# Fourier stage: scaling of w_out moved from VectorE to ScalarE and GpSimd, four loads in flight, another order of table loads, and six weight copies in a later stage

## What was changed

The scaling leaves VectorE: ScalarE multiplies the eight first row blocks in place by the norm weight, after its copies of groups 3 to 10, and GpSimd multiplies all twelve by the gate into bf16, after it has issued its copies. There are four buffers for loads (placed over `wab`, which is dead by then) and four for stores. SyncE loads four row blocks at once; it issues the table of block kb + 2 as soon as block kb is multiplied and before that block's stores of the result; the stores of `w_out` rows come in blocks 1 to 3, four at a time. The Fourier stage issues 4 copies of expert weights instead of 10, the backward scan 4 as before, and the forward scan 16 instead of 10.

```diff
--- before.py
+++ after.py
@@ -222,6 +222,7 @@
                     wdt = sb("wdt", [128, KC, 32], BF16)
                     abc = sb("abc", [128, 32])
                 with region():
+                    wab_at = -(-nc.sbuf_base // 32) * 32
                     wab = sb("wab", [128, KC, 2, 512], BF16)
                     pe_t = sb("pe_t", [128, HN, 512], BF16)
                     qo_t = sb("qo_t", [128, HN, 512], BF16)
@@ -234,8 +235,8 @@
                         qsb = [sb("qsb%d" % i, [128, 512]) for i in range(2)]
                         fourA = [sb("fourA%d" % i, [128, 4, 514], BF16) for i in range(2)]
                         fourB = [sb("fourB%d" % i, [128, 4, 512], BF16) for i in range(2)]
-                        wof = [sb("wof%d" % i, [128, D]) for i in range(2)]
-                        wob = [sb("wob%d" % i, [128, D], BF16) for i in range(2)]
+                        wob = [sb("wob%d" % i, [128, D], BF16) for i in range(4)]
+                    wof = [nc.alloc_sbuf_tensor_at("sb_wof%d" % i, [128, D], F32, offset=wab_at + i * 4096) for i in range(4)]
                 tabs = [nc.alloc_sbuf_tensor_at("sb_tabs%d" % i, [128, HN, 2, 512], BF16, offset=uT_at + i * HN * 2048) for i in range(2)]
             with region():
                 xq = [sb("xq%d" % i, [128, 8, 4, 128], BF16) for i in range(2)]
@@ -593,7 +594,7 @@
                 cast_list.append((dst[ex * 128:(ex + 1) * 128, :], src.rearrange("e p k f -> e p (k f)")[ex]))
 
 
-        C_FOUR, C_PH0, C_PH1, N_PH1 = 24, 34, 38, 10
+        C_FOUR, C_PH0, C_PH1, N_PH1 = 24, 28, 32, 16
         C_OUT = C_PH1 + N_PH1
         C_ROUTE = 58
 
@@ -783,38 +784,39 @@
         d_fA = [sem3("d_fA%d" % i) for i in range(2)]
         s_fold, s_pmm, s_ppa, s_ppv, s_mid, s_mida = sem3("s_fold"), sem3("s_pmm"), sem3("s_ppa"), sem3("s_ppv"), sem3("s_mid"), sem3("s_mida")
         s_dmm, s_dq, s_dout, s_top = sem3("s_dmm"), sem3("s_dq"), sem3("s_dout"), sem3("s_top")
-        d_wof = [sem3("d_wof%d" % i) for i in range(2)]
-        d_wob = [sem3("d_wob%d" % i) for i in range(2)]
-        s_wob, d_wzs = sem3("s_wob"), sem("d_wzs")
+        d_wof = [sem3("d_wof%d" % i) for i in range(4)]
+        d_wob = [sem3("d_wob%d" % i) for i in range(4)]
+        s_wsc, s_wob, d_wzs = sem3("s_wsc"), sem3("s_wob"), sem("d_wzs")
 
         def four_sp(sp):
             sp.dma_start(out=wab[:, :, :, :], in_=wab_s[:, :, :, :]).then_inc(d_ab, 16)
             sp.dma_start(out=alt[:, :], in_=alt_d[:, :]).then_inc(d_ab, 16)
 
             def load_wo(k):
-                if k >= 2:
-                    sp.wait_ge(s_wob, k - 1)
-                sp.dma_start(out=wof[k % 2][:, :], in_=w_out_v[:, k, :]).then_inc(d_wof[k % 2], 16)
+                if k >= 4:
+                    sp.wait_ge(s_wob, k - 3)
+                sp.dma_start(out=wof[k % 4][:, :], in_=w_out_v[:, k, :]).then_inc(d_wof[k % 4], 16)
 
             def store_wo(k):
                 sp.wait_ge(s_wob, k + 1)
-                sp.dma_start(out=wout_s[:, k, :], in_=wob[k % 2][:, :]).then_inc(d_wob[k % 2], 16)
+                sp.dma_start(out=wout_s[:, k, :], in_=wob[k % 4][:, :]).then_inc(d_wob[k % 4], 16)
 
             sp.wait_ge(s_fold, 8)
             sp.wait_ge(s_mid, 1)
             for kb in range(2):
                 sp.dma_start(out=tabs[kb][:, :, :, :], in_=dft_d[kb]).then_inc(d_tab[kb], 16)
             sp.wait_ge(s_pmm, 2 * HN)
-            for k in range(2):
+            for k in range(4):
                 load_wo(k)
             for kb in range(4):
-                for k in range(3 * kb, 3 * kb + 3):
-                    store_wo(k)
-                    if k + 2 < 12:
-                        load_wo(k + 2)
-                if kb >= 1 and kb < 3:
-                    sp.wait_ge(s_dmm, 4 * kb)
-                    sp.dma_start(out=tabs[(kb + 1) % 2][:, :, :, :], in_=dft_d[kb + 1]).then_inc(d_tab[(kb + 1) % 2], 16)
+                if kb >= 1:
+                    for k in range(4 * kb - 4, 4 * kb):
+                        store_wo(k)
+                        if k + 4 < 12:
+                            load_wo(k + 4)
+                if kb < 2:
+                    sp.wait_ge(s_dmm, 4 * kb + 4)
+                    sp.dma_start(out=tabs[kb][:, :, :, :], in_=dft_d[kb + 2]).then_inc(d_tab[kb], 16)
                 sp.wait_ge(s_dout, 8 * kb + 8)
                 na = 512
                 if kb == 3:
@@ -826,13 +828,22 @@
                 sp.dma_start(out=four_v[:, :, b0:b0 + nb], in_=fourB[kb % 2][:, :, 0:nb]).then_inc(d_fA[kb % 2], 16)
             for i in range(2):
                 sp.wait_ge(d_fA[i], 64)
-                sp.wait_ge(d_wob[i], 16 * 6)
+            for i in range(4):
+                sp.wait_ge(d_wob[i], 16 * 3)
 
         def four_pool(pool):
             for s in conv_sems:
                 pool.sem_clear(s)
             pool.dma_start(out=wz_s[:, :, :], in_=w_in_v[:, :, 0:1024]).then_inc(d_wzs, 16)
             cast_weights(pool, C_FOUR, C_PH0)
+            for k in range(12):
+                if k < 8:
+                    pool.wait_ge(s_wsc, k + 1)
+                else:
+                    pool.wait_ge(d_wof[k % 4], 16 * (k // 4 + 1))
+                if k >= 4:
+                    pool.wait_ge(d_wob[k % 4], 16 * (k // 4))
+                pool.tensor_tensor(out=wob[k % 4][:, :], in0=wof[k % 4][:, :], in1=g12[:, 0, :], op=ALU.mult).then_inc(s_wob, 1)
 
         def four_pe(pe):
             pe.wait_ge(d_ab, 32)
@@ -884,6 +895,10 @@
                 if n >= 2:
                     act.wait_ge(s_dout, 2 * (n - 2) + 2)
                 act.copy(out=qsb[n % 2][:, :], in_=banks[2 * (n % 3) + 1][:, :]).then_inc(s_dq, 1)
+                k = n - 3
+                if 0 <= k < 8:
+                    act.wait_ge(d_wof[k % 4], 16 * (k // 4 + 1))
+                    act.activation(out=wof[k % 4][:, :], in_=wof[k % 4][:, :], func=AF.Copy, scale=pp[:, PP_SN + k:PP_SN + k + 1]).then_inc(s_wsc, 1)
 
         def four_dve(dve):
             lo, hi = TC, TC + T
@@ -907,16 +922,7 @@
             for i in range(12, HN):
                 dve.wait_ge(s_pmm, 2 * i + 2)
                 dve.tensor_copy(out=qo_t[:, i, :], in_=banks[2 * (i % 3) + 1][:, :]).then_inc(s_ppv, 1)
-            def gated_w(k):
-                dve.wait_ge(d_wof[k % 2], 16 * (k // 2 + 1))
-                if k >= 2:
-                    dve.wait_ge(d_wob[k % 2], 16 * (k // 2))
-                dve.scalar_tensor_tensor(out=wob[k % 2][:, :], in0=wof[k % 2][:, :], scalar=pp[:, PP_SN + k:PP_SN + k + 1] if k < 8 else 1.0,
-                                         in1=g12[:, 0, :], op0=ALU.mult, op1=ALU.mult).then_inc(s_wob, 1)
-
             for n in range(16):
-                if n % 4 < 3:
-                    gated_w(3 * (n // 4) + n % 4)
                 kb, g, par = n // 4, n % 4, (n // 4) % 2
                 bp = banks[2 * (n % 3)]
                 dve.wait_ge(s_dq, n + 1)
```

## The computation

```python
def ssd_mixer(z, xbc, ...):
    ...
    return rmsnorm(y, norm_w), h_f, h_b

def fourier_mixer(f, w_four):
    b, l = f.shape[0], f.shape[1]
    fg = f.reshape(b, l, FOURIER_GROUPS, FOURIER_CH).astype(jnp.float32)
    spec = jnp.fft.fft2(fg, axes=(1, 3), norm='ortho').real.astype(f.dtype)
    return jnp.einsum('blgc,gcd->blgd', spec, w_four).reshape(b, l, D_FOURIER)

def reference(...):
    ...
        z_l, xbc_l, dt_l, f_l = split_proj(prj_l)
    ...
        mix_l = jnp.concatenate([y_l, fourier_mixer(f_l, w_four[layer])], axis=-1) @ w_out[layer]
        x = x + g1 * mix_l
    ...
        x = x + g2 * hier_moe(modulate(rmsnorm(x, norm2[layer]), sh2, sc2), w_rg[layer], b_rg[layer],
                              w_re[layer], b_re[layer], w_eg[layer], w_eu[layer], w_ed[layer])
    return rmsnorm(x, final_norm)
```

## Where the time went without the edit

| what | value |
|---|---|
| time, median of 3 runs | 2973.96 us (2963.51 to 2974.13) |
| profiled execution's own time | 2990.35 us |
| span of its slowest core (core 3) | 2988.7 us |
| spans of the 8 cores | 2896.4 to 2988.7 us |
| busy, share of the span | PE 67%, DVE 48%, ACT 39%, POOL 34% |
| from 640 us to 940 us: software queue (GpSimd's copies) | 2480 packets, 12.58 MB, 30.9% of 16 engines' time |
| from 740 to 780 us: PE busy, granted clock, DMA share | 28.93 of 40 us, 0.83, 0.98 |
| from 780 to 820 us: the same | 28.63 of 40 us, 0.87, 1.00 |
| from 820 to 860 us: the same | 24.04 of 40 us, 0.84, 0.88 |
| from 1070 to 1400 us (forward scan): PE, DVE, ACT busy, DMA share | 234.34, 252.36, 280.59 of 330 us, 0.57 |

### Profiler output for the unedited kernel

One profiled execution on the slowest core, in us unless ns is written; L12 is line 12 of the kernel. 1 busy time (PEld: TensorE's weight loads), 2 busy tenths in 40 slices (PEclk: granted clock), 3 DMA queues, 4 the chain that ended last, 5 costly groups with the idle time before them and its releaser, 6 DMA issues.

```text
span 2988.7 us, 38508 instructions; the slowest of 8 cores (2896.4 to 2988.7 us)
## 1 busy us (share of the span) xinstructions
PE 2002.7 (67%) x11654; PEld 1046.5 (35%) x11654; DVE 1420.8 (48%) x1631; ACT 1151.4 (39%) x1962; POOL 1006.4 (34%) x746
## 2 busy tenths in 40 slices
PE   5563988756676567777498898326688888888100
PEld 1223444423233434444255555113334333334000
DVE  1123699994024557778134434552232332323457
ACT  2332555531002578888265665101122222222122
POOL 1224000000004546666355454123355555554000
PEclk9777999888887889999799999658899999999655
DMA  8446665968973856544878675879999876684798
GB/s 263 154 167 202 103 135 121 183 120 160 185 231 119 224 169 185 176 137 133 259 205 229 198 227 152 130 186 260 227 229 259 241 175 166 153 233 121 244 329 355
DMA packets 220460, 578.63 MB, mean 194 GB/s; under 512 B 38620, under 2 KB 116956, under 8 KB 198504
## 3 DMA queue, kind: packets, MB, share of 16 engines
q0 software_dynamic: 68800, 242.40, 38.4%
q1 hardware_dynamic: 151464, 333.76, 34.5%
HBM read 801.26 MB, written 226.76 MB: 344 GB/s over the span
## 4 chain that ended last, share of the span: by engine, by line
PE 30%; DMA 20%; DVE 19%; issue 15%; another core or an unknown queue 6%; ACT 5%; POOL 2%; SPq 1%; DVEq 1%; ACTq 0%; POOLq 0%
PE ps_bank L1902 6%; DVE sb_acc L777 6%; DMA out<-sb_of 5%; PE ps_bank L1493 3%; DMA sb_wof<-w_out 3%; DVE sb_mt L1366 3%; DMA sb_Wgu<-wgu,sb_widx 2%; PE ps_bank L661 2%; PE ps_bank L462 2%; PE ps_bank L850 2%; PE ps_bank L1921 2%; DMA sb_xt<-x 2%; DMA sb_bq<-tok_s 2%; DMA sb_Wd<-w_ed,sb_widx 2%
## 5 line engine op out<-in xcount | busy, mean ns | idle before, releaser
L1902 PE MATMUL ps_bank<-sb_Wgu,sb_hTx 128*128 128x512 bf16 x1536 | 379.3, 404 | 38.2 <-DMA sb_Wgu<-wgu,sb_widx 32.3
L777 DVE SCALAR_TENSOR_TENSOR sb_acc<-sb_pre,sb_cpar,sb_acc 128x4356 f32<-128x4356 bf16 x64 | 304.3, 4755 | 7.1 <-DVE sb_acc L777 0.5
L661 PE MATMUL ps_bank<-sb_uT,sb_wcb 128*128 128x512 bf16 (+1 forms) x1152 | 263.4, 386 | 7.6 <-ACT sb_pre L711 7.6
L1976 DVE TENSOR_TENSOR sb_actb<-ps_bank,sb_sgb 128x512 bf16<-128x512 f32 x96 | 66.4, 692 | 377.5 <-PE ps_bank L1902 195.7
L1902 PEld LDWEIGHTS ps_bank<-sb_Wgu,sb_hTx 128*128 128x128 bf16 x1536 | 151.8, 103 | 232.0 <-issue 91.5
L1940 ACT COPY sb_hTx<-ps_bank 128x512 bf16<-128x512 bf16 x96 | 56.2, 585 | 377.4 <-remote 228.3
L1921 PE MATMUL ps_bank<-sb_Wd,sb_actT 128*128 128x512 bf16 x768 | 185.2, 385 | 10.7 <-DMA sb_Wd<-w_ed,sb_widx 9.2
L1366 DVE TENSOR_TENSOR sb_mt<-ps_bank,sb_eb 128x1024 bf16<-128x1024 f32 x128 | 156.1, 1220 | 62.0 <-ACT sb_eb L1297 56.0
L1820 POOL DMA_INDIRECT sb_Wgu<-wgu,sb_widx x96 | 98.7, 1028 | 209.7 <-PE ps_bank L1902 97.7
L1967 DVE TENSOR_TENSOR sb_yblk<-ps_bank,sb_g 128x512 f32<-128x512 f32 x192 | 123.4, 684 | 84.0 <-DMA bc_s<-sb_post 44.2
L661 PEld LDWEIGHTS ps_bank<-sb_uT,sb_wcb 128*128 128x128 bf16 x1152 | 114.8, 102 | 126.9 <-issue 27.7
(11 more groups left out here) (278 smaller groups left out, 4096.7 us busy)
## 6 DMA issues: line engine op xcount, KB each, us to landing
sb_xt<-x SPq DMA_DIRECT2D x64, 512.0 KB, 5.6
wgu<-w_eg POOLq DMA_DIRECT2D x32, 1024.0 KB, 24.0
wgu<-w_eu POOLq DMA_DIRECT2D x32, 1024.0 KB, 11.5
sb_wm<-w_mod SPq DMA_DIRECT2D x12, 2048.0 KB
sb_tabs<-dft_tab SPq DMA_DIRECT2D x4, 4096.0 KB, 26.1
sb_xq<-tok_s SPq DMA_DIRECT2D x16, 1024.0 KB, 8.1
y_s<-sb_yout SPq DMA_DIRECT2D x32, 512.0 KB, 4.4
sb_yt<-y_s SPq DMA_DIRECT2D x32, 512.0 KB, 7.7
```

Of the source, the lines that this page charges most:

```text
L661: mm = pe.matmul(psA[g % 4][:, 0:n], lhsT=wb[:, kc, j * 128:(j + 1) * 128], rhs=uT[:, kc, tok0:tok0 + n], start=(kc == 0), stop=(kc == KC ...
L777: dve.scalar_tensor_tensor(out=ab[:, :], in0=pb[:, tap:tap + CL], scalar=cpar[:, cc, tap:tap + 1], in1=ab[:, :], op0=ALU.mult, op1=ALU.add ...
L1902: mm = pe.matmul(dst[:, :], lhsT=hTb[t % 2][:, kc, :], rhs=Wgu[t % NSTR][:, off + kc * 512:off + (kc + 1) * 512], start=(kc == 0), stop=(k ...
```

## Forecast, written ahead of the run

TensorE was taken to bound the stretch at 117.3 us; savings of 21.1 us (VectorE), 20 us (tables) and 8 us (clock) gave 49 us, less 3 us charged, net 46 us: 2928 us, range 2908 to 2952.

## Measured

The edit saved 1.5% of the run time.

| | before | changed |
|---|---|---|
| median time of 10 runs each | 2976.92 us | 2943.04 us |
| lowest run | 2952.81 us | 2903.66 us |
| ratio, with 95% interval | | 0.9845 (0.979 to 0.9899) |
| span of core 3 in the profiled execution | 2988.7 us | 2909.4 us |
| projection's last matmul to last block matmul, core 3 | 174.1 us | 118.2 us |

The account below looks back on a forecast made before the run.

Parts of the forecast that it names:

- The bound and the size of the stretch: From projection's end to last block matmul, TensorE should set the pace: 117.3 of 174 us needed, 56.7 us lost.
- The 21.1 us that TensorE waited for VectorE: In the Fourier stage, TensorE's waits for VectorE, stuck scaling w_out behind loads; all 21.1 us go when scaling leaves VectorE.
- The tables: In the Fourier stage, tables no longer stand behind w_out stores in SyncE's order: 20 of 25.1 us of waits saved.
- The lower clock: Fourier stage matmuls run at the lower clock after waits; with fewer waits, 8 of 10.5 us go.
- What the copies cost later: Six copies return in the forward scan, DMA share 0.57 to about 0.7; 3 us charged for later loads and busier GpSimd.
- The way to the other side: ScalarE's in-order wait for w_out rows delays its copies, extra copies delay forward-scan loads: about 2990 us; chance slower 0.03.
- The sum: Whole kernel: 49 us saved on the path, less 3 us charged, net 46 us faster.

## Afterwards

### Why the time was right and its causes were not

**What made the kernel faster.** In the Fourier stage the DMA engines were full, and six of ten copies of expert weights moved out of it. From 780 to 820 us the DMA share fell from 1.00 to 0.57. The kernel before with only these six copies moved had its stretch from the end of the projection to the last block matmul cut from 170.6 to 133.6 us: 37 of the 51 us that the whole change saves there. The other 14 us come from asking for tables ahead of the `w_out` stores: with that order added and nothing else, the stretch took 118.2 us, and the whole change takes 119.5 us. How the 51 us are shared out depends on which part is taken first: with everything changed but the copies the stretch took 151.6 us, 19 us less than before, and moving the copies then brought the remaining 32 us. From either side the copies are the larger part.

**The bound and the size of the stretch.** The prediction said that TensorE should set the pace in this stretch, needs 117.3 us, and loses 56.7 us on core 3. Right: the changed kernel takes 118.2 us on that core.

**The 21.1 us that TensorE waited for VectorE.** The prediction counted them as saved because the scaling of `w_out` left VectorE. The size was right, and the cause was not the one that counts. With VectorE doing all of the scaling in the otherwise changed kernel, behind its outputs and with four buffers, no core waited for it. With only the copies moved, and VectorE, two buffers and the old order kept, the wait fell from 21.7 us on the mean to nothing. VectorE was never short of time, since its scaling takes 1.3 us for a row block; it stood behind loads, 68.3 us in all on core 3, the first of them 43.26 us long, and with only the copies moved it waited 18.1 us for them: the loads were long because the DMA engines were full. With everything changed but the copies TensorE's wait for VectorE was gone too, but its waits for tables rose by 8.9 us. So the new owner of the scaling, with its buffers and order, can end that wait by itself, and while the engines are full part of it comes back under another name.

**The tables.** The prediction took 20 of 25.1 us, by their place in SyncE's order, and let the copies act on the first table alone. Measured on core 3: 23.9 us saved, 1.2 left. The copies alone did about half of it, 21.2 to 11.0 us on the mean of the cores, and the order the rest. But the order needs free engines. With tables first and the copies back in the stage the tables' waits were not 21.2 us, as before, but 30.1 us on the mean; the third table took 53 us from its issue to the first matmul on it, and 15 us in the changed kernel with its tables put behind the stores, where the engines were free but the table was asked for 27 us late. The step that failed is the copies' part in the sum: the prediction priced the six copies at 45 us of engine time, which the trace confirms (45.6 us), and then gave them hardly a share of the sum, although the rows that it had read showed the engines full. Read that way, the copies' own 45 us would have been the first estimate of the gain. Taking them away three at a time saved 16.9 and then 20.1 us, of the 22.8 us of engine time that three copies take.

**The lower clock.** Taken as 8 of 10.5 us. On core 3 the 118.2 us less 117.3 us and 1.2 us of waits leave nothing for it, and the granted clock was 1.00 (2.4 GHz) from 740 to 860 us, where it had been 0.83 to 0.87. So all 10.5 us came back.

**What the copies cost later.** The prediction charged 3 us in the forward scan and a DMA share of about 0.7. The share was 0.69, and the forward scan, from its first to its last `mt` tile, stayed at 336.7 and 336.4 us: nothing is paid there. That ScalarE and VectorE set its pace, busy about 248 and 227 of 285 us in both kernels, is an argument from these shares; no run tried it. Between the stretch and the forward scan 2.2 us were lost on the mean (152.0 to 154.1 us); the cause stays open, and the cores of either kernel spread by 8 to 11 us there. The copies do not explain it: with them back in the Fourier stage and the rest changed the same part took 157.0 us.

**The way to the other side.** The prediction's way to a slower kernel was that ScalarE, by its in-order wait for `w_out` rows, holds up its copies of TensorE's results. In the changed kernel ScalarE never waited for such a row within the stretch. With the copies of expert weights back it did, 46.2 us in five waits on core 3, and TensorE still lost nothing to ScalarE. The prediction gave this to the three pairs of PSUM banks. The runs show it for waits up to 9.7 us; the longest, 21.9 us, fell for the most part into TensorE's own wait for a table.

**The sum.** 51.1 us less in the stretch, 2.2 us more behind it and 0.3 us less in the forward scan make 49 us on the mean of the cores; the times give 46 us (30 to 63), the prediction was 46. The number came out because the bound and the waits were rightly counted, not because their causes were: whatever frees the waits, TensorE cannot get below its 117 us, and the change held both what the prediction credited and what did the work. That the two agree so closely is partly luck. In the one profiled execution of each kernel the mean span of the cores fell by 61 us, of which 15 us lie behind the forward scan, where the kernels are the same: that part took 1512.6 us before, 1497.3 us in the changed kernel, and from 1487.6 to 1512.3 us in the six kernels with parts of the change.

The Trainium skill's page "DMA: Bandwidth & Descriptors" says, under "Issuing engines are not separate DMA queues", that DMAs issued from ScalarE, SyncE or GpSimd run on the same 16 engines and interleave. The trace agrees: copies issued by GpSimd and loads issued by SyncE shared 190 us as 48.7% and 44.8%, and when the first fell to 24.7% the second rose to 52.7%.

### What to carry to other kernels

Where the DMA share of a stage is 1.00, a wait for an engine that itself stands behind a load is a wait for DMA: count what each queue takes of the 16 engines. Moving DMA work out of such a stage gave back most of its engine time here (37 us for 45.6 us), and in a stage with a share of 0.57 it cost nothing. The order of the big loads is a matter of three lines, and it paid in full only with the engines free. Before an operation is moved to other engines, ask whether its engine was late or only waiting; undoing that one part with the rest kept answers it in one run.

### What the runs showed of the hardware

- The two kinds of DMA took very different engine time for a MB as the profile counts it. GpSimd's copies, f32 read and bf16 written from HBM to HBM, took 92.5 us of all 16 engines for 12.58 MB, 7.4 us per MB; SyncE's transfers took 44.8% of 190 us, 85.1 us, for 22.86 MB, 3.7 us per MB. In the changed kernel it was 7.5 and 3.2 us. The profile counts the copies by what they write, and they read twice as much, so for a MB read they come to 3.7 us.
- A store took 42.10 us to be issued on SyncE's queue, from 806.08 us, while a 4 MB table issued at 799.90 us and the copies were under way at a DMA share of 1.00; the same store took 6.23 us in the changed kernel, with fewer copies. The issue itself can hold up all that stands behind it; that the full engines were the reason is likely and was not tried apart.
The Trainium skill's page "TensorE: Matmul & The Clock Gate" tells, under "Part 1: The HAM clock gate (the "warmup" mystery)", of a peak-current limit that takes a whole die to 13/16 of the clock when three of its cores run dense matmuls. The 0.81 agrees with 13/16.
